# First norm of a four-layer transformer: modulation chunks in pairs, each followed by its quarter of the norm and of the first projection pair

## The edit

The chunks are loaded one by one in the order 0, 4, 1, 5, 2, 6, 3, 7 (before: in twos, 0 and 1 first). The first projection load comes behind chunk 4, the second behind chunk 5. On TensorE each pair (shift b, scale b+4) is preceded by piece b of the norm's turns and followed by the products of pair 0 with k tiles 2b and 2b+1, for all four token tiles. ScalarE and VectorE work piece by piece too; the split of weight load 0 stands behind piece 0, that of load 1 behind piece 1. Two tables (SUMS and TAILS) are loaded and copied later, and some later chunks and a Fourier step move back by one load.

```diff
-            for j in range(0, STARTING, 2):
-                if j == FIRST_WEIGHTS:
-                    project_load(0)
...
+            for b in range(STARTING // 2):
+                for j in (b, b + STARTING // 2):
+                    slot, dst, before = ada_place(0, j)
+                    if before:
+                        sp.wait_ge(*ada_used(*before))
+                    sp.dma_start(dst, ada_w(0)[0].rearrange("(p k) c -> p k c", k=8)[:, :, 256 * j:256 * j + 256]) \
+                        .then_inc(*made(f"ada_weights{slot}", 0, j, by=16))
+                if b < 2:
+                    project_load(b)
...
# TensorE
+                for b in range(4) if l == 0 else ():
+                    for g in range(2):
+                        first_norm_turn(g, [b])
+                    modulation(l, b)
+                    modulation(l, b + 4)
+                    modulation_end()
+                    for t in pair_tiles(l, 0):
+                        some(0, b // 2, t, [2 * b, 2 * b + 1])
...
-            modulation(0, 0)
-            modulation(0, 1)
-            first_norm_turn(0)
-            first_norm_turn(1, range(2))
-            for j in range(2, STARTING):
-                modulation(0, j)
-            modulation_end()
...
# ScalarE
+            def first_pieces(b):
+                act.wait_ge(*upto("scales", l, st, b))
+                if b:
+                    act.wait_ge(*upto("norm_low", l, st, 0, b - 1))
+                ps = take("h", l, st, 0, b)
+                for k in range(2):
+                    c = 2 * b + k
+                    last = nc.scalar.activation(G[:, 0, N * k:N * k + N], ps[:, N * k:N * k + N], ACT.Identity,
+                                                scale=scl[:, 0, c:c + 1], bias=modc[:, l, c, 0:1])
+                last.then_inc(*made("drained_act", "h", l, st, 0, b))
+                for g in range(2):
+                    act.wait_ge(*drained("h", l, st, g, b))
+                    nc.scalar.activation(HTH[:, 2 * b:2 * b + 2, N * g:N * g + N], ...
...
             def project(l):
+                for b in range(4) if l == 0 else ():
+                    modulation(l, b)
+                    modulation(l, b + 4)
+                    modulation_end()
+                    first_pieces(b)
+                    if b < 2:
+                        split(b)
                 if l == 0:
-                    act.wait_ge(*upto("sums_set"))
+                    split(2)
...
# VectorE
+            def first_pieces(b):
+                dve.wait_ge(*drained("mod", l, b + 4))
+                V.tensor_scalar(scl[:, 0:2, 2 * b:2 * b + 2], ...
+                    .then_inc(*made("scales", l, st, b))
...
             def project(l):
+                for b in range(4) if l == 0 else ():
+                    first_pieces(b)
+                    if b < 2:
+                        split(b)
+                if l == 0:
+                    split(2)
```

More of the change, by code:

```diff
@@ L262, in fourier_after @@
 def fourier_after(l, p, half, t):
-    if l >= 2 or (p, half) != (1, 0):
+    if l >= 2 or (p, half) != (1, 1):
         return []
@@ L303 @@
 STARTING = 8
-FIRST_WEIGHTS = 6
 GATES_AT = 9
@@ L325, in scan @@
         return [spots[i * 16 // n] for i in range(n)]
-    give([("win", 0, *win_loads(0)[n]) for n in (0, 1, 2, 3, 3)] + scan(0, 7))
+    give([("win", 0, *win_loads(0)[n]) for n in (1, 2, 2, 3, 3)] + scan(0, 7))
     give(feed_forward(0, 31))
@@ L493, in block_kernel @@
         AWH = place("AWH", hth_at, [P, 2, 8, 256])
-        AWH2 = place("AWH2", hth_at, [P, 8, 512])
         A1 = sb("A1", [P, NF * 512])
@@ L498, in block_kernel @@
         HTL = place("HTL", a2, [P, KD, 512], F32R)
-        AWL2 = place("AWL2", a2, [P, 8, 512])
         hidden = {}
@@ L556, in cut @@
             return A2[:, start:start + n]
-        STAGE = A1[:, 0:2304]
+        STAGE = cut(7680, 2304)
         G = cut(4096, 1024).rearrange("p (b c) -> p b c", b=2)
@@ L563, in block_kernel @@
         AWX2 = cut(5120, 4096).rearrange("p (k c) -> p k c", k=8)
-        AW2 = (AWH2[:, :, :], AWX2, AWL2[:, :, :])
+        AW2 = (AWX2, A1[:, 0:4096].rearrange("p (k c) -> p k c", k=8), A1[:, 4864:8960].rearrange("p (k c) -> p k c", k=8))
         DIAGS = cut(7168, 512).rearrange("p (t c) -> p t c", t=4)
@@ L760, in block_kernel @@
         ada_chunks = [(l, j) for l in range(4) for j in range(ADA)]
+        in_turn = [(0, j) for b in range(STARTING // 2) for j in (b, b + STARTING // 2)] + ada_chunks[STARTING:]
         ada_spot = {c: spot for spot, cs in ada_by.items() for c in cs}
@@ L768, in ada_place @@
             if group[0] == "start":
-                pair, half = j // 2, j % 2
-                return 8 + pair % 3, AW2[pair % 3][:, :, 256 * half:256 * half + 256], (l, j - 5) if pair >= 3 else None
+                pair, half = j % 4, j // 4
+                return 8 + 3 * half + pair % 3, AW2[pair % 3][:, :, 256 * half:256 * half + 256], (l, 4) if pair >= 3 else None
             slots = {"projection": (5, 6), "feed_forward": (2, 3, 4), 1: (1, 7)}.get(group[0], (1,))
@@ L792, in ada_loaded @@
             slot = ada_place(l, j)[0]
-            return upto(f"ada_weights{slot}", l, j // 2 * 2 if slot >= 8 else j)
+            return upto(f"ada_weights{slot}", l, j)
         def sum_slot(l, j):
-            n = ada_chunks.index((l, j))
-            return n % 2, ada_chunks[n - 2] if n >= 2 else None
+            n = in_turn.index((l, j))
+            return n % 2, in_turn[n - 2] if n >= 2 else None
         def ada_w(l):
@@ L825, in ada_load @@
                 elif group[0] == "projection":
-                    sp.wait_ge(*(upto("product", "bias") if slot == 5 else upto("sums_set")))
+                    sp.wait_ge(*ada_used(0, 6 if slot == 5 else 5))
                 elif group[0] == "feed_forward":
@@ L863, in project_load @@
                         .then_inc(*made(f"weights{n % RAW}", key, by=16))
-            for j in range(0, STARTING, 2):
-                if j == FIRST_WEIGHTS:
-                    project_load(0)
[L868 to L872, removed]
+            for b in range(STARTING // 2):
[7 more added lines that the diff above has]
+                    project_load(b)
             def load_tables():
                 for name, dst, src in (
-                    ("stage_in", STAGE[:, 0:2048], io["t_sums"].rearrange("p d c -> p (d c)")),
-                    ("stage_in", STAGE[:, 2048:2304], io["t_tails"].rearrange("p d c -> p (d c)")),
                     ("masks_in", tb_masks[:, :, :, :].rearrange("p d j c -> p (d j c)"), io["t_masks"].rearrange("p d c -> p (d c)")),
@@ L884, in load_tables, with load_stage @@
                     sp.dma_start(dst, src).then_inc(*made(name, by=16))
+            def load_stage():
+                sp.wait_ge(*ada_used(0, STARTING - 1))
+                sp.dma_start(STAGE[:, 0:2048], io["t_sums"].rearrange("p d c -> p (d c)")).then_inc(*made("stage_in", by=16))
+                sp.dma_start(STAGE[:, 2048:2304], io["t_tails"].rearrange("p d c -> p (d c)")).then_inc(*made("stage_in", by=16))
             beside_loads = [c for c in ada_chunks if ada_group(ada_spot[c])[0] in ("projection", "feed_forward")]
@@ L895, in _ @@
                 sem = f"weights{n % RAW}"
-                if n == 0:
+                if n < 2:
                     continue
@@ L945, in _ @@
                         ada_load(*beside_loads.pop(0))
+                    if n == RAW:
+                        load_stage()
             for t in X_TILES:
@@ L1093, in open_bank @@
                     b = NBANKS + 1 - late_queries(key[1]).index(key[2])
+                elif key[:3] == ("h", 0, "mix"):
+                    b = (NBANKS - 1, 0)[key[3]]
                 elif key[0] in fixed:
@@ L1256, in some @@
                         last.then_inc(*made("project_part", l, p))
+                for b in range(4) if l == 0 else ():
[6 more added lines that the diff above has]
+                        some(0, b // 2, t, [2 * b, 2 * b + 1])
                 for p, half, t in project_steps(l):
                     key, ks = ("win", l, p, half), win_depth(l, p, half)
-                    if l == 3 and p == 0:
+                    if l == 0 and p == 0:
+                        pass
+                    elif l == 3 and p == 0:
                         if t == 0:
@@ L1271, in project @@
                         some(p, half, t, ks)
-                    if (l, p, half, t) == (0, 0, 0, 0):
-                        first_norm_turn(1, range(2, 4))
                     if (l, p, t) == (1, 0, 1):
@@ L1747, in _ @@
             pe.wait_ge(*upto("cond_repeated"))
-            mod_bank.update({"sum": NBANKS, "mod": NBANKS + 1})
-            modulation(0, 0)
-            modulation(0, 1)
-            first_norm_turn(0)
-            first_norm_turn(1, range(2))
-            for j in range(2, STARTING):
-                modulation(0, j)
-            modulation_end()
-            mod_bank.clear()
-            for b in (NBANKS, NBANKS + 1):
```

(39 more changed lines are left out.)

## The program it belongs to

```python
mod = silu_c @ w_ada[l] + b_ada[l]
sh_a, sc_a, g_a, sh_f, sc_f, g_f = jnp.split(mod[:, None, :], 6, axis=-1)
mc = jnp.split(silu_cc @ w_ada[l][:, :n_c] + b_ada[l][:n_c], n_c // d)
hx = rmsnorm(x) * (1 + sc_a) + sh_a
hc = rmsnorm(ctx) * (1 + mc[1]) + mc[0]
ux = hx @ w_in[l]
uc = hc @ w_in[l]
```

## Where the time went without the edit

| | us |
|---|---|
| median of three runs | 1880.06 |
| lowest, highest | 1878.88, 1881.65 |
| profiled execution, its own time | 1880.8 |
| span of its profile | 1879.0 |
| TensorE busy | 1739.0 (93%) |
| VectorE busy | 1277.7 (68%) |
| ScalarE busy | 833.4 (44%) |
| TensorE's mean granted clock | 0.966 |

### Profiler output for the unedited kernel

The page is one execution under the profiler, slowest core; times in us unless marked ns, Lnnn a source line. Parts: engine busy times, 40 slices in busy tenths (PEclk is TensorE's granted clock), DMA queues, the critical chain, the costliest instruction groups (busy, mean ns, idle before and its releaser), DMA issues.

```text
span 1879.0 us, 28348 instructions
## 1 busy us (share of the span) xinstructions
PE 1739.0 (93%) x11006; PEld 1502.0 (80%) x11006; DVE 1277.7 (68%) x2266; ACT 833.4 (44%) x1639; POOL 83.3 (4%) x154
## 2 busy tenths in 40 slices
PE   5999897999999999898788999998899999989998
PEld 3778776898888888777576999776799987779996
DVE  1455887568796657478774778878688785665554
ACT  2534763342222223335643444456544436665442
POOL 1001042000000000001020000000000000000000
PEclk9899998999999999999788999999999999999999
DMA  9533021256456654233423898643399865416653
GB/s 305 175 112 96 24 90 47 68 169 189 153 192 186 190 182 151 79 116 94 135 91 111 261 262 273 241 146 68 112 289 273 273 243 157 102 46 182 185 174 133
DMA packets 338565, 299.41 MB, mean 159 GB/s; under 512 B 7984, under 2 KB 292384, under 8 KB 338304
## 3 DMA queue, kind: packets, MB, share of 16 engines
q1 hardware_dynamic: 337008, 293.44, 51.2%
q0 software_dynamic: 1424, 4.16, 0.9%
HBM read 296.52 MB, written 1.05 MB: 158 GB/s over the span
## 4 chain that ended last, share of the span: by engine, by line
PE 78%; DVE 8%; DMA 5%; ACT 4%; issue 3%; SPq 0%; POOL 0%; DVEq 0%; ACTq 0%; POOLq 0%
PE bank L1108 76%; PE bank L1122 2%; DMA AWH<-in_w_ada 1%; ACT whigh L1779 1%; DMA raw<-in_ffn_w_out 1%; DMA raw<-in_w_down 1%; DVE A L2823 1%; DVE wlow L2369 1%; DMA raw<-in_w_up 1%; ACT A L2058 1%; DVE ACC L2385 1%; DVE nmax L2796 0%; DVE PTA L2830 0%; DMA A<-in_hg_norm 0%; DMA raw<-in_ffn_w_in 0%
## 5 line engine op out<-in xcount | busy, mean ns | idle before, releaser
L2369 DVE TENSOR_TENSOR wlow<-raw,whigh 128x2048 fp32r<-128x2048 f32 (+2 forms) x183 | 409.6, 2243 | 221.4 <-ACT whigh L1779 221.2
L1779 ACT ACTIVATE whigh<-raw 128x2048 fp32r<-128x2048 f32 (+2 forms) x183 | 343.1, 1879 | 334.7 <-PE bank L1108 107.9
L1108 PE MATMUL bank<-HTH,whigh 128*128 128x256 f32 (+1 forms) x1440 | 446.0, 310 | 6.6 <-issue 5.4
L1108 PE MATMUL bank<-HTH,wlow 128*128 128x256 f32 (+1 forms) x1440 | 442.3, 307 | 0.0
L1108 PE MATMUL bank<-HTL,whigh 128*128 128x256 f32 (+1 forms) x1440 | 442.2, 307 | 0.0
L1108 PEld LDWEIGHTS bank<-HTH,whigh 128*128 128x128 f32 x1440 | 274.5, 191 | 19.3 <-issue 5.8
L1108 PEld LDWEIGHTS bank<-HTH,wlow 128*128 128x128 f32 x1440 | 274.4, 191 | 12.6
L1108 PEld LDWEIGHTS bank<-HTL,whigh 128*128 128x128 f32 x1440 | 274.5, 191 | 11.8
L2385 DVE SCALAR_TENSOR_TENSOR ACC<-A,cond,ACC 128x256 f32<-128x256 f32 x546 | 257.4, 484 | 16.5
L1108 PE MATMUL bank<-whigh,HTH 128*128 128x512 f32 (+1 forms) x560 | 218.6, 390 | 23.9 <-DVE HTL L2693 6.1
L1108 PE MATMUL bank<-whigh,HTL 128*128 128x512 f32 (+1 forms) x560 | 212.7, 380 | 0.0
(11 more groups left out here) (247 smaller groups left out, 2202.0 us busy)
## 6 DMA issues: line engine op xcount, KB each, us to landing
raw<-in_ffn_w_in SPq DMA_DIRECT2D x88, 512.0 KB, 5.5
A<-in_ada_w SPq DMA_DIRECT2D x38, 1024.0 KB, 6.7
A<-in_w_ada SPq DMA_DIRECT2D x28, 1024.0 KB, 5.4
raw<-in_w_gate SPq DMA_DIRECT2D x44, 512.0 KB, 4.9
raw<-in_w_up SPq DMA_DIRECT2D x44, 512.0 KB, 6.3
raw<-in_ffn_w_out SPq DMA_DIRECT2D x20, 1024.0 KB, 6.0
raw<-in_w_down SPq DMA_DIRECT2D x18, 1024.0 KB, 6.0
raw<-in_w_in SPq DMA_DIRECT2D x14, 1024.0 KB, 5.6
```

The costliest lines, as they stand in the source:

```text
L1108: return nc.tensor.matmul(out, lhsT, rhs, start=start, stop=stop, skip_group_check=True)
L1779: nc.scalar.activation(parts(loads[n])[0], raw_slot(loads[n]), ACT.Copy).then_inc(*made("split_high", loads[n]))
L2369: V.tensor_tensor(low, raw_slot(loads[n]), as_float(high), ALU.subtract).then_inc(*made("split_low", loads[n]))
```

## A guess before measuring

How early TensorE gets through chunks, norm turns and pair 0 was taken to bound the kernel. Idle time of 23 us less 14 us winnable, plus 6 us for clock falls, gave 1895 us (1882 to 1909, 8 chances in 10).

## Measured

Change in run time: +1.0%.

The changed kernel takes 1897.98 us (1896.86 to 1899.40, 4 runs) against 1880.53 us (1878.88 to 1881.65, 4 runs) on the same chip: 17.45 us more. The quotient of the two medians is 1.0093; the ratio on record, which is not worked out from the medians, is 1.0104 (95% interval 1.0087 to 1.012). Its profiled execution took 1899.4 us, with a span of 1897.6 us and a mean granted clock of 0.961.

The account below looks back on a forecast made before the run.

Parts of the forecast that it names:

- What the waits of a piece cost: TensorE before each piece's products: 3.3 us of chain plus 1.5 us for sum copies and bias add, 4.8 us a piece.
- The split of the first weights: In piece 0, this split stands behind the norm's pieces on ScalarE and VectorE, adding about 4 us.
- Idle time: TensorE, early part of the kernel: idle time becomes 23 us against 8.9 us between 20 and 60 us before.
- the loads would no longer bind: Early loads: 12 MB need some 35 us at 383 GB/s and should no longer hold TensorE up.
- The clock: TensorE's early work: full clock wins about 5.5 us; gaps before pieces lower the clock again, put in at 6 us.
- The sum: Whole kernel: 23 - 14 = 9 us slower at full clock, plus 6 us for clock falls, giving 1895 us.
- The strongest way to be wrong: Before the pieces: earlier products and short gaps hide most of the chain, about 1873 us; faster by over 0.2%: 0.11.

## Looking back

### Why the prediction was right

The forecast was 1895 us, 1882 to 1909, from a loss of 15 us: 14 us more idle time of TensorE, and slow work that nearly cancels (5.5 us gained, 6 us new). Measured were 1897.98 us.

**Main cause.** The change made the kernel slower by 17.45 us (ratio 1.0104, 1.0087 to 1.012) because it put the products of each piece of the norm right behind the chunks that the piece needs. TensorE runs in program order, and between the last small product of the chunks and the first product of the piece lies a chain on ScalarE and VectorE: bias add, scale, drain, high part, low part. It was exposed once, 3.3 us; now it is exposed before each of four pieces. The loss is read at a mark late in the first projection, the start of VectorE's eleventh split of weights: 168.7 us in the kernel before, 184.0 us in the changed one, so 15.3 us, of which 15.1 us are idle time of TensorE. The run that isolates the cause moved the next piece's chunks and turns ahead of the products of this one on TensorE, on top of an early split of the first weights. The mark came at 164.8 us in place of 182.1 with the early split alone, and the ratio to the kernel before fell from 1.0083 (1.0051 to 1.0115) to 1.0014 (0.9991 to 1.0038).

**What the waits of a piece cost.** The prediction took 3.3 us of chain and 1.5 us for copies of sums and the bias add, 4.8 us a piece. The trace has 3.2 us, and 0.6 us twice: 4.4 us. Right, a little high.

**The split of the first weights.** It was said to add about 4 us behind the first piece. The first wait is 7.1 us against 3.2 us for the others, so 3.9 us. With this split alone moved ahead the wait was 3.2 us, but the mark came only 1.9 us earlier.

**Idle time.** 23 us were forecast where the kernel before had 8.9. Measured were 22.9 us from 20 to 90 us, of which 1.3 us are the wait for the norm's roots at its start. Another 1.0 us is lost before 20 us: the norm's turns now stand ahead of the first chunk, so that TensorE's first chunk work no longer starts at 19.0 us, and it waits for the roots until 21.3 us. The sum had no term for this, 2.3 us in all; that it came out all the same is in part luck, since the waits of the pieces were taken 1.6 us too high.

**That the loads would no longer bind.** Right: between 20 and 92 us TensorE waits 4.2 us for a chunk before and for none after. That is all that the paired loads bought, and up to the mark the idle time is 15.1 us more even so.

**The clock.** The prediction counted some 5.5 us of slow work in the kernel before as a gain, and put in 6 us for new falls of the clock: 0.5 us in all. Up to the mark TensorE ran the same 780 matmuls in both kernels and was busy for 140.54 us before and 140.71 us after, so the difference is 0.2 us, less than chance moves it. With the waits filled with matmuls whose results nobody reads, the granted clock stayed at 1.00 and the mark came 7.3 us earlier, 0.7 us of it from ahead of the first filling. So about 6.6 us is the price in the changed kernel; the kernel before pays nearly the same in one long stretch (clock 0.60 and 0.55 from 40 to 60 us), since it is busy as long for the same work. Both terms were a little low, and they cancel as forecast. The work behind a wait shows the level itself. Here are some of TensorE's instructions behind the wait of the second piece, in the changed kernel:

```profile
53.88 0.76 PE L1116 MATMUL bank<-whigh,HTH 128*128 128x512 f32 x1 [3.24 <-DVE HTL L2581]
55.29 0.63 PE L1116 MATMUL bank<-whigh,HTH 128*128 128x512 f32 x1
55.72 0.63 PE L1116 MATMUL bank<-wlow,HTH 128*128 128x512 f32 x1
57.59 0.39 PE L1116 MATMUL bank<-whigh,HTH 128*128 128x512 f32 x1
57.82 0.39 PE L1116 MATMUL bank<-wlow,HTH 128*128 128x512 f32 x1
```

The starts are 0.43 us apart at first (the lower level, 1.2 GHz) and 0.23 us from 57.4 us on (2.4 GHz). The Trainium skill (TensorE: Matmul & The Clock Gate, Wait — 56ns, not 53.3ns?) gives 426.7 and 215.7 ns from start to start for back-to-back matmuls of 512 columns at the two levels. The trace agrees at the lower one; at the full one its 227 ns (57.36 to 60.77 us, 15 steps) are somewhat more, and the trace decides.

**The sum.** It gave 15 us and the time 1895 us; at the mark, 15.3 us are lost. The other 2 us of the 17.45 are not explained. In the two profiled executions the difference is 12.5 to 15.6 us from the mark as far as 1325 us and reaches 18.7 us by 1587 us. From about 1140 us on the same work is slower: 2641 matmuls take 424.4 us of TensorE's time from 1140 to 1591 us before, and 2643 take 430.2 us from 1152 to 1610 us after, at a mean granted clock of 0.99 and 0.98. No experiment took this apart. With the new loads and late tables in place and the chunks one piece ahead, the profiled execution lost nothing there: it led by 3.9 us at the mark and by 3.7 us at the end.

**The strongest way to be wrong** was that products of earlier pieces would hide the chain, at about 1873 us. As the change is written they can't: the products of a piece stand ahead of the next piece's chunks, and what follows those chunks is only the next piece's products. With the chunks one piece ahead they do hide it, and the kernel came to 1877.49 us on a chip where the kernel before took 1876.48: level with it, not ahead.

**What was not the cause.** The new loads and the late tables, kept under the old order of work, left 4.7 of the 15.3 us at the mark, at a ratio of 1.0045 (1.0019 to 1.007). None of it is idle time: TensorE is idle for 27.97 us up to the mark, for 28.16 us in the kernel before, and busy 4.9 us longer for the same matmuls. About as much as the 4.7 us comes from how that kernel was built: it waits 2.9 us for the drain of a piece that the kernel before has drained by then, and some 1.7 us of slow work follow (an estimate from the granted clock of 0.77, 0.50 and 0.88 in the 6 us behind that wait). With the new loads and chunks one piece ahead, nothing is lost at the mark. So the loads and tables are at worst a cost that depends on the order.

### What to carry to other kernels

Work cut in pieces so that it can start earlier on an engine that runs in program order exposes the whole chain of the other engines once a piece, unless the next piece's producing work is placed ahead of this piece's consuming work. Before cutting, set pieces times chain against the wait that the cut removes: here four times 3.2 us and the rest against 4.2 us. Set the work at the lower clock against that of the kernel before as well: here both have about as much of it, and it cancels. Removing a wait can return less than its length when the work moves into a slow stretch, and more when the clock stays up: one piece ahead returned 11.3 us of idle time and 6.0 us of slow work.

### What the runs showed of the hardware that was not expected

In the changed kernel the granted clock went down and up once a piece, where waits of 3.2 us for the chain of ScalarE and VectorE stand between some 12 us of work. The Trainium skill (TensorE: Matmul & The Clock Gate, HAM oscillation — how this bites in real kernels) tells of such a swing in a loop that waits for DMA before each k tile. Here the trace shows it with no DMA wait at all, behind waits for VectorE. Idle matmuls of 2.8 us in each such wait, which left 0.6 us of it, and of 6.25 us in the first of 7.1 us, held the clock at 1.00.

The clock did not fall at the end of such a wait but at its start: at 30.0, 50.4, 67.5 and 84.6 us, where the waits begin at 30.3, 50.6, 67.3 and 84.2 us. (The falls are read from the granted clock in windows of 0.25 and 0.5 us.) Two of them lie ahead of the wait, among products of two columns and waits of 0.6 us. So the runs don't show how long a wait must be to bring the clock down.

And with the split of the first weights alone moved ahead, 3.9 us less of waiting gave only 1.9 us at the mark (the start of the eleventh split of weights), with the same 56 instructions behind three of the waits taking 2.5 us longer in sum.
